# Folding SSM chunk states in bulk on GpSimd, and storing attention by quarter

## What was changed

DVE no longer folds in C1. GpSimd folds all even chunks in bulk at distances 1, 2, 4 and 8, with up to 32 chunks in an operation (`bulk`: a product, an addition, the crossed product, an addition), takes 7 sequential steps at distance 16, and unfolds at distances 8, 4, 2 and 1 in the same way. The carries of both directions are taken together. Each quarter of `acc16` has its own semaphore for its stores. DVE evicts bank 0 of both heads where ACT evicted the second head's. SyncE passes the barrier behind B later than it reports to it, and the users of the memory that `acc16` shares wait for the stores themselves.

```diff
+            e.wait_ge(bar, 5 * n_stage[name])
+
+        def stage_leave(e, name):
+            n_stage[name] += 1
+            e.drain().then_inc(bar, 1)
+
+        def stage_enter(e, name):
             e.wait_ge(bar, 5 * n_stage[name])
...
-        s_ao = sem("s_ao")
+        s_ao = [sem(f"s_ao{i}") for i in range(4)]
...
             acc16 = sb("acc16", [128, 2, SEG], F32, pb)
-            fh = sb("fh", [128, 2, 8, 16], F32, pb)
-            fq = sb("fq", [128, 2, 8, 16], F32, pb)
-            wos = [sb(f"wos{i}", [128, 1024], F32, pb) for i in range(2)]
+            fh = sb("fh", [128, 2, 32, 16], F32, pb)
+            APW = sb("APW", [128, 4, 2, 2, 32], F32, pb)
+            wos = [sb(f"wos{i}", [128, 512], F32, pb) for i in range(2)]
...
+        def evA_14(p, u, bank, h):
+            return 20 * p + 3 * u + (1 + h if bank == 0 else 3)
+
+        def evA_16(p, u, bank):
+            return 20 * p + 12 + 2 * u + bank + 1
...
+                if p == 3:
+                    stage_leave(e, "sync")
+                e.wait_ge(s_evA, 20 * (p + 1))
                 e.wait_ge(s_evD, 8 * (p + 1))
                 for u in range(4):
                     c0 = u * 1024
                     for h in range(2):
                         dn = 64 - h
                         e.dma_start(out=attn_s.ap()[2 * p + h, :, c0:c0 + 1024],
-                                    in_=acc16[64 * h:64 * h + 64, h, c0:c0 + 1024]).then_inc(s_ao, 16)
+                                    in_=acc16[64 * h:64 * h + 64, h, c0:c0 + 1024]).then_inc(s_ao[u], 16)
                         e.dma_start(out=den_s.ap()[2 * p + h:2 * p + h + 1, c0:c0 + 1024],
-                                    in_=acc16[dn:dn + 1, h, c0:c0 + 1024]).then_inc(s_ao, 16)
+                                    in_=acc16[dn:dn + 1, h, c0:c0 + 1024]).then_inc(s_ao[u], 16)
                 if p + 2 < 4:
                     i = p % 2
                     e.wait_ge(s_pvB, NG * (p + 1))
                     sp_b_kq(e, p + 2)
                     sp_b_v(e, p + 2)
-            e.wait_ge(s_ao, 1024)
+            stage_enter(e, "sync")
...
-                    if kind == "d14" and gi in BANK_END[kind]:
+                    if kind == "d14" and gi == 7:
                         e.wait_ge(s_pvB, m + 1)
-                        if p and gi == 5:
-                            e.wait_ge(s_ao, 256 * p)
-                        ev14(e, e.activation, 1, u, gi // 6, func=AF.Copy).then_inc(s_evC, 1)
+                        if p:
+                            e.wait_ge(s_ao[u], 64 * p)
+                        ev14(e, e.activation, 1, u, 1, func=AF.Copy).then_inc(s_evC, 1)
...
                         e.wait_ge(s_pvA, m + 1)
                         if p and gi == 5:
-                            e.wait_ge(s_ao, 256 * p)
+                            e.wait_ge(s_ao[u], 64 * p)
                         ev14(e, e.tensor_copy, 0, u, gi // 6).then_inc(s_evA, 1)
+                        if gi == 5:
+                            e.wait_ge(s_pvB, m + 1)
+                            ev14(e, e.tensor_copy, 1, u, 0).then_inc(s_evA, 1)
...
                 e.wait_ge(s_gown, v + 1)
-                even = bass.AP(Gx, 2 * 64 + q, [[129 * 64, 128], [32, 2], [128, 63]])
-                odd = bass.AP(Gx, (1 + 2 * dr) * 64 + q, [[129 * 64, 128], [32, 2], [128, 63]])
-                e.scalar_tensor_tensor(out=even, in0=odd, scalar=A32[:, 0, 0, q:q + 1], in1=even, op0=ALU.mult,
-                                       op1=ALU.add).then_inc(s_cmb, 1)
                 for i in range(3):
-                    if i == 1:
-                        e.wait_ge(s_cmb, v + 1)
-                        for comp in range(2):
-                            ev_ = bass.AP(Gx, 2 * 64 + 32 * comp + q, [[129 * 64, 128], [128, 63]])
-                            od_ = bass.AP(Gx, (1 + 2 * dr) * 64 + 32 * (1 - comp) + q, [[129 * 64, 128], [128, 63]])
-                            e.scalar_tensor_tensor(out=ev_, in0=od_, scalar=A32[:, 1, comp, q:q + 1], in1=ev_, op0=ALU.mult, op1=ALU.add)
...
+        LEVELS = (1, 2, 4, 8)
+        SCAN = 16
...
+            def power(lev, a, dr, n):
+                if lev == 0:
+                    return bass.AP(A32, a * 64 + 16 * dr, [[128, 128], [32, 2], [0, n], [1, 16]])
+                return bass.AP(APW, (lev - 1) * 128 + a * 64 + 16 * dr, [[4 * 128, 128], [32, 2], [0, n], [1, 16]])
+
+            def states(n, step, cnt, dr, swap=False):
+                return bass.AP(Gx, n * 64 + 16 * dr + (32 if swap else 0),
+                               [[129 * 64, 128], [-32 if swap else 32, 2], [64 * step, cnt], [1, 16]])
+
+            def bulk(lev, dst0, src0, step, cnt, dr):
+                t_ = fh[:, :, 0:cnt, :]
+                tt(t_, states(src0, step, cnt, dr), power(lev, 0, dr, cnt), ALU.mult)
+                tt(states(dst0, step, cnt, dr), t_, states(dst0, step, cnt, dr), ALU.add)
+                tt(t_, states(src0, step, cnt, dr, True), power(lev, 1, dr, cnt), ALU.mult)
+                tt(states(dst0, step, cnt, dr), t_, states(dst0, step, cnt, dr), ALU.add)
+
+            def pieces(cnt):
+                return [(i, min(32, cnt - i)) for i in range(0, cnt, 32)]
+
+            n_cast = 14
+
+            def cast():
+                nonlocal n_cast
+                if n_cast < 44:
+                    pool_cast(e, n_cast)
+                    n_cast += 1
+
             c_po.up(e.memset(cacc[:], 0.0))
+            for lev in range(4):
+                src = A32[:] if lev == 0 else APW[:, lev - 1, :, :, :]
+                own()
+                for a in range(2):
+                    c_po.up(e.tensor_tensor(out=ctm[a][:], in0=src[:, a, 1, :], in1=src[:, a, 1, :], op=ALU.mult))
+                    c_po.up(e.tensor_tensor(out=ctm[2 + a][:], in0=src[:, 0, 0, :], in1=src[:, 1, a, :], op=ALU.mult))
+                own()
+                for a in range(2):
+                    c_po.up(e.tensor_tensor(out=APW[:, lev, 0, a, :], in0=ctm[0][:], in1=ctm[1][:], op=ALU.subtract))
+                    c_po.up(e.tensor_tensor(out=APW[:, lev, 1, a, :], in0=ctm[2 + a][:], in1=ctm[2 + a][:], op=ALU.add))
+            for lev, s in enumerate(LEVELS):
+                for dr in range(2):
+                    for i0, cnt in pieces(64 // s - 1):
+                        n0 = 2 * s * (i0 + 1)
+                        bulk(lev, n0, n0 + (s if dr else -s), 2 * s, cnt, dr)
+                        cast()
...
-            for st in range(63):
+            for st in range(128 // SCAN - 1):
                 b2 = st % 2
-                dd = (128 - 4 * st) * 64 + 16
-                h_in = bass.AP(Gx, 2 * st * 64, [[129 * 64, 128], [32, 2], [dd, 2], [1, 16]])
-                h_sw = bass.AP(Gx, 2 * st * 64 + 32, [[129 * 64, 128], [-32, 2], [dd, 2], [1, 16]])
-                h_out = bass.AP(Gx, (2 * st + 2) * 64, [[129 * 64, 128], [32, 2], [dd - 256, 2], [1, 16]])
+                n_in, n_out = SCAN * st, SCAN * (st + 1)
...
-                if st % 2 == 1 and 14 + st // 2 < 44:
-                    pool_cast(e, 14 + st // 2)
-            for dr in range(2):
-                for k0 in range(0, 64, 8):
-                    src = (2 * k0 + 2 * dr) * 64 + 16 * dr
-                    f_in = bass.AP(Gx, src, [[129 * 64, 128], [32, 2], [128, 8], [1, 16]])
-                    f_sw = bass.AP(Gx, src + 32, [[129 * 64, 128], [-32, 2], [128, 8], [1, 16]])
-                    f_out = bass.AP(Gx, (2 * k0 + 1) * 64 + 16 * dr, [[129 * 64, 128], [32, 2], [128, 8], [1, 16]])
-                    own()
...
+            for lev, s in reversed(list(enumerate(LEVELS))):
+                for dr in range(2):
+                    for i0, cnt in pieces(64 // s):
+                        n0 = s * (2 * i0 + 1)
+                        bulk(lev, n0, n0 + (s if dr else -s), 2 * s, cnt, dr)
+                        cast()
+            while n_cast < 44:
+                cast()
...
         def sp_c3(e):
+            sp_uown(e, 1)
+            for u in range(4):
+                e.wait_ge(s_ao[u], 256)
             e.dma_start(out=dent[:], in_=bass.AP(den_s, 0, [[256, 128], [1, 256]])).then_inc(s_den, 16)
-            sp_uown(e, 1)
             for g in range(32):
...
                 if g == 8:
+                    for u in range(4):
+                        e.wait_ge(s_ao[u], 256)
                     e.dma_start(out=wglu_b[:], in_=w_glu.ap().rearrange("(kc p) n -> p kc n", p=128)).then_inc(s_wglu, 16)
```

More of the change, by code:

```diff
@@ L1016, in build @@
         dsk = sb("dsk", [128, 32], F32, psc)
-        A64 = sb("A64", [128, 2, 2, 32], F32, psc)
-        fillM = sb("fillM", [128, 32], F32, psc)
+        fillM = sb("fillM", [128, 160], F32, psc)
         with ExitStack() as pb:
@@ L1102, in sp_b @@
                     sp_b_v(e, 1)
-                e.wait_ge(s_evA, 16 * (p + 1))
+                if p == 3:
+                    stage_leave(e, "sync")
+                e.wait_ge(s_evA, 20 * (p + 1))
                 e.wait_ge(s_evD, 8 * (p + 1))
@@ L1153, in pe_b @@
```

(94 more changed lines are left out.)

## The program it belongs to

```python
DILATION_BRANCHES = ((128, 1), (512, 4), (2048, 16))

def _dilated_attention(q, k, v):
    ...
        for kp, vp, half, dil in branches:
            ...
            sc = jnp.where(valid[None, None], sc, -jnp.inf)
            m = jnp.max(sc, axis=-1, keepdims=True)
            p = jnp.exp(sc - m)
            den = jnp.sum(p, axis=-1, keepdims=True)
            o = jnp.einsum('bhqn,bqnhd->bqhd', p / den, vg.astype(jnp.float32))
    ...

def _s5_direction(ug, lam_re, lam_im, log_dt, b_re, b_im, c_re, c_im, reverse):
    ...
    elems = (jnp.broadcast_to(a_re, shape), jnp.broadcast_to(a_im, shape), bu_re, bu_im)
    _, _, h_re, h_im = lax.associative_scan(_complex_linear_combine, elems,
                                            reverse=reverse, axis=1)
    return (jnp.einsum('bsgp,gcp->bsgc', h_re, c_re)
            - jnp.einsum('bsgp,gcp->bsgc', h_im, c_im))
```

## Baseline

| what | value |
|---|---|
| time, median of 3 runs | 2385.22 us (2383.15 to 2392.51) |
| the profiled execution | 2385.03 us, span 2383.5 us |
| slowest and fastest core | 2383.5 and 2357.4 us |
| C1: first to last GpSimd mask product, last fold on DVE | 714.0 to 822.4, 836.5 us |
| SyncE's issues of the first attention loads | 817.0 to 841.5 us |
| B: first and last mask product of DVE | 843.9 and 1114.8 us |
| B: start of GpSimd's last unfold operation | 1121.0 us |
| B: last store of attention landed | 1129.8 us |
| C1, 780 to 810 us: DVE, PE, ACT, POOL busy | 30.0, 20.0, 13.3, 16.6 of 30 us |
| B, 1000 to 1050 us: DVE, PE, ACT, POOL busy | 41.6, 40.0, 45.1, 41.2 of 50 us |

### One profiled run, no edit

How to read it: one execution, slowest core, us unless ns; L and a number is a source line. 1 busy time by engine, 2 the same in 40 slices (tenths; PEclk the granted TensorE clock), 3 DMA queues, 4 the chain that set the end, 5 groups by cost and what they waited for, 6 DMA issues and landing times.

```text
span 2383.5 us, 38793 instructions; the slowest of 8 cores (2357.4 to 2383.5 us)
## 1 busy us (share of the span) xinstructions
PE 2040.7 (86%) x12178; PEld 1012.5 (42%) x12178; DVE 1254.7 (53%) x2132; ACT 1034.2 (43%) x1391; POOL 831.8 (35%) x1032
## 2 busy tenths in 40 slices
PE   1999948999976676575866999999999999999996
PEld 1555524444432344343542444444444444444442
DVE  5464357888878976677854324243432424343322
ACT  2676733433314477676633334233333434233311
POOL 0076890010316477887632112121121122121101
PEclk9999978999989998898887999999999999999998
DMA  8899874655786678884569545537272645624140
GB/s 281 259 317 310 297 238 158 197 175 173 219 233 204 180 176 176 196 171 112 143 168 201 151 100 177 142 109 199 67 192 71 208 111 167 152 98 148 58 149 35
DMA packets 244084, 412.21 MB, mean 173 GB/s; under 512 B 109136, under 2 KB 144208, under 8 KB 229616
## 3 DMA queue, kind: packets, MB, share of 16 engines
q1 hardware_dynamic: 218704, 307.08, 44.9%
q0 software_dynamic: 18992, 81.42, 12.1%
q10 hardware_dynamic: 6192, 21.22, 2.8%
HBM read 351.42 MB, written 88.08 MB: 184 GB/s over the span
## 4 chain that ended last, share of the span: by engine, by line
PE 58%; DVE 11%; issue 9%; POOL 8%; DMA 6%; ACT 4%; SPq 3%; DVEq 0%; ACTq 0%; POOLq 0%
PE ps_h L1904 26%; PE ps_h L1927 13%; PE ps_fr L1884 5%; PE pj_ps L747 4%; POOL t L591 3%; ACT pT L1182 2%; DVE t L938 2%; POOL XY L591 2%; DVE t L945 2%; DMA wam<-waT 2%; DVE pT L1218 2%; PE ps_acc L1161 1%; DMA W_s<-Wt 1%; PE ps_fr L1872 1%; PE ps_fr L1863 1%
## 5 line engine op out<-in xcount | busy, mean ns | idle before, releaser
L1904 PE MATMUL ps_h<-h2T,w 128*128 128x512 bf16 x2256 | 503.7, 381 | 5.1 <-ACT h2T L1999 4.7
L1826 POOL TENSOR_TENSOR sacc<-sacc,sqr 128x512 f32<-128x512 f32 x160 | 202.5, 1266 | 800.8 <-ACT sqr L1943 792.4
L1904 PEld LDWEIGHTS ps_h<-h2T,w 128*128 128x128 bf16 x2256 | 221.2, 98 | 282.3 <-issue 22.2
L2112 DVE TENSOR_TENSOR actT<-ps_h,silu 128x512 bf16<-128x512 f32 x176 | 121.7, 692 | 412.1 <-PE ps_h L1904 297.0
L1927 PE MATMUL ps_h<-actT,w_b 128*128 128x512 bf16 x1408 | 305.2, 379 | 0.0
L2017 ACT ACTIVATE silu<-ps_h 128x512 f32<-128x512 f32 x176 | 104.8, 596 | 382.2 <-PE ps_h L1904 381.9
L747 PE MATMUL pj_ps<-xn,win_b 128*128 128x512 bf16 x1088 | 252.0, 383 | 0.9 <-DVE vo L958 0.2
L1927 PEld LDWEIGHTS ps_h<-actT,w_b 128*128 128x128 bf16 x1408 | 137.8, 98 | 166.1
L1182 ACT ACTIVATE pT<-ps_s 128x1024 bf16<-128x1024 f32 x192 | 188.5, 1034 | 34.7 <-PE ps_s L1137 34.0
L1218 DVE TENSOR_TENSOR pT<-pT,maskT 128x1024 bf16<-128x1024 bf16 x192 | 145.8, 768 | 45.2 <-ACT pT L1182 40.6
L2134 DVE SCALAR_TENSOR_TENSOR xq<-ps_h,modc,xq 128x512 f32<-128x512 f32 x64 | 48.1, 751 | 222.3 <-PE ps_h L1927 222.3
(11 more groups left out here) (233 smaller groups left out, 3222.3 us busy)
## 6 DMA issues: line engine op xcount, KB each, us to landing
xt<-xothT SPq DMA_DIRECT2D x48, 1024.0 KB, 12.5
w<-w1b SPq DMA_DIRECT2D x141, 256.0 KB, 2.9
w<-w3b SPq DMA_DIRECT2D x141, 256.0 KB, 3.6
xt<-xaT SPq DMA_DIRECT2D x24, 1024.0 KB, 14.0
Uc<-Us SPq DMA_DIRECT2D x64, 256.0 KB, 4.0
xq<-xres POOLq DMA_DIRECT2D x8, 2048.0 KB, 10.9
y_out<-xq POOLq DMA_DIRECT2D x32, 512.0 KB, 6.2
wam<-waT ACTq DMA_DIRECT2D x30, 512.0 KB, 11.3
```

The costliest lines, as they stand in the source:

```text
L1826: e.tensor_tensor(out=sacc[i % 2][:], in0=sacc[i % 2][:], in1=sqr[g % 2][:], op=ALU.add).then_inc(s_add, 1)
L1904: i = e.matmul(out=h_bank(tt, 2 * j + wi)[:], lhsT=w13[k % NW][:, wi, kc, :], rhs=h2T[:, kc, :], start=(kc == 0), stop=(kc == 7))
L2112: e.tensor_tensor(out=actT[:, j, :], in0=h_bank(tt, 2 * j + 1)[:], in1=silu[k % 2][:], op=ALU.mult).then_inc(s_act, 1)
```

## A guess before measuring

Reductions were taken as bound by DVE, attention by DVE and GpSimd keeping each other waiting. Terms: -23 - 27 - 5 - 12 + 84 + 10 - 7 = +20, plus some 5 us, giving 2410 us, between 2368 and 2438.

## Measured

Slower: a run takes 0.91% more time than it did.

The kernel with the change takes 2411.27 us (median; 2405.67 us and up), 1.0091 times the kernel before, 95% interval 1.0075 to 1.0107: about 22 us slower. In its profiled execution the slowest core's span is 2408.3 us.

The account below looks back on a forecast made before the run.

Parts of the forecast that it names:

- the chunk reductions: Ahead of attention: without DVE's two folds each of 32 steps falls from 3.7 to about 2.8 us, 23 us won.
- The blocking term: Attention: one mask product passes per GpSimd operation of about 1024 elements; 48 groups take 3.0 us, not 1.25; 84 us lost.
- The rival: Attention: three pT buffers let two products through between GpSimd operations; loss about 30 us, time about 2357 us; chance faster 0.2.
- The waits for stores: Attention: evictions wait 36.4 us in all for the previous pair's stores; storing by quarter wins about 27 us back.
- groups behind GpSimd's end: Late attention, once GpSimd has finished: groups go a little faster, 7 us won.
- an eviction taken off ACT: Attention: the eviction moved off ACT wins a few us more, 5 us in the sum.
- the 16 operations of 480 and 512 elements: Attention: GpSimd's operations of about 500 elements, also alternating with mask products, lose 10 us more.
- GpSimd's own time: GpSimd has slightly more elements in all, some 5 us lost.
- the tail: Behind attention: the barrier no longer waits for the last stores, about 12 us won.

## Afterwards

### Why the prediction was right, and which of its terms were off

The forecast was 2410 us, 25 us above the 2385 us of the kernel before; measured were 2411 us and about 22 us, as the kernel before, run again beside the changed one, took 2388 us.

**The main cause.** GpSimd's operations over up to 1024 f32 elements, 2.3 us each, hold up DVE's mask product, which has two SBUF inputs, for almost their whole length, one product for each operation. With the same operations cut to one chunk each, the other chunks left unfolded, the kernel took 2350.91 us in place of 2411.27, and the time from the first to the last mask product fell from 324 to 270 us. With the same elements in operations of at most 512 it took 2383.64 us and that stretch 290 us, and with at most 256 elements the stretch was 262 us, so it is the length of an instruction and not the work in it. The gains elsewhere, 19 us in the chunk reductions, which no longer fold on DVE, and 12 us behind attention, do not make up for it.

The Trainium skill, page "SBUF — State Buffer", section "Who interferes with whom", says that a DVE instruction with two SBUF inputs contends with a GpSimd instruction that reads SBUF, by an exclusive lock, and that one with at most one SBUF input, outside the 2-port modes, does not. The trace agrees: 0.67 to 2.94 us for the mask product, 0.67 to 0.68 us for the evictions from PSUM.

**The blocking term, forecast 84 us, measured about 73.** The 48 operations of 992 or 1024 elements fill two stretches of 66 us each with 24 and 25 mask products counted. The changed kernel, core 3, by windows (us; busy us and count of PE, PEld, DVE and ACT, only of instructions that write or read `pT`, which for DVE is the mask product; PEclk, DMA share, GB/s):

```profile
832.00:898.00 66.00, 23.88 (x168) 16.30 (x168) 60.85 (x24) 25.64 (x26) 0.52 0.50 106
992.00:1058.00 66.00, 25.06 (x174) 16.88 (x171) 59.74 (x25) 25.58 (x26) 0.50 0.67 165
```

That is 132 us for 48 groups, 2.75 us each. Before, a group took (269 - 34) / 192 = 1.22 us with the waits for stores taken out, so 132 - 48 x 1.22 = 73 us are lost. The forecast had added the two durations, 2.35 + 0.67 = 3.0 us; the turns are shorter. The starts of the GpSimd operations are 2.7 us apart, where the shortest durations of the two, 2.33 and 0.67 us, add up to 3.0, so part of the two durations must overlap after all.

**One product for each operation, or two.** The rival had been that ACT, running ahead over three `pT` buffers, lets two products through at a time, for 2357 us. It did not: with 1024 elements the engines take strict turns. Nor does ACT run ahead: it waits 114.8 us for scores (34.0 before), since TensorE's next scores stand in its queue behind the `pT` product of a group before, for which TensorE waits 94.0 us for DVE (44.5 before).

**The waits for stores, forecast 27 us won: this step was mis-sized both ways.** ACT waited 30 to 37 us for stores before, by core, and 0 to 1.1 us in the changed kernel (DVE up to 2.5 us), which is slow enough for the stores to be done. But the other 144 groups go at (324 - 132) / 144 = 1.33 us, not faster than the 1.22 of before as forecast (7 us for groups behind GpSimd's end and 5 us for an eviction taken off ACT), and 16 us go back there. The windows of the mask product alone show where (core 3 of the changed kernel, us; busy us and count; PEclk, DMA share, GB/s):

```profile
900.00:915.00 15.00, 8.71 (x11) 0.88 0.29 54
...
944.00:961.00 17.00, 7.43 (x11) 0.90 0.96 179
961.00:972.00 11.00, 3.67 (x5) 0.68 0.90 172
...
1058.00:1100.00 42.00, 21.91 (x32) 0.89 0.33 59
1100.00:1150.00 50.00, 28.37 (x42) 1.00 0.71 166
```

Beside the operations of 480 elements a group takes 15 / 11 = 1.36 us; at this rate the 16 operations of 480 and 512 elements, forecast at 10 us, cost some 3 us. Between 944 and 972 us, with the DMA engines busy at 0.90 and more, 16 groups take 28 us, 8 us more than at 1.22 us each. Behind GpSimd's end a group takes 92 / 74 = 1.24 us, so nothing of the forecast 7 us came. One late transfer has a name: `w_o` comes in halves that are used 6 groups after their load is issued in place of 14: ACT waits for them 12.9 us on the slowest core and 5.6 us on the median one. With that lead restored the wait vanished, attention fell by 3 us and the time by some 4 us, with overlapping intervals. What the second eviction on DVE costs was not isolated. The stretch of 55 us more is by this 73 - 34 + 16, where the 16 is what the other two leave and no measurement of its own; the forecast had 84 - 27 - 2 us for the same three, also 55. That the two agree is luck.

**How much the stores by quarter are worth at full pace** the runs show as well, and it is less than I had thought. With the attention part of the change alone put into the kernel before, the span of the mask products fell by 13 us, and the time did not fall (1.0024, 0.9996 to 1.0053), as GpSimd then ended last. There the span went with ACT's wait for the `w_o` halves: 237 us on the core that waited 1.5 us, 256 to 265 us on the five that waited 14 to 18 us. So the shorter lead that came with the halves may have taken back a good part of what the stores gave; this kernel was not run with the longer lead. With the short operations and the longer lead of `w_o` the span fell by 7 us against before, with waits of 14.0 us for one store and 9.0 us for one load of values, and DMA engines 0.98 busy in the same wait on another core.

**GpSimd's own time, forecast 5 us more for slightly more elements: the premise and the sign were wrong.** Its scan, folds and unfolds go over 62208 elements a partition, by their shapes and counts, in place of 32512 (252 operations of 64 and 64 of 256). That is nearly twice as many, as GpSimd took over DVE's folds, and it ended 237 us behind the first mask product in place of 277. What fell is the number of operations, 108 in place of 316: each pays a fixed part, by an estimate from the shortest durations of 64 and 256 elements (0.317 and 0.717 us) about 0.18 us, and may wait for a mask product. The 252 operations of 64 elements took 131 us before, 0.52 us each, where the shortest took 0.32. And the carries, taken for both directions at once, take 19 us in place of 30. This is what let the tail of 12 us be won: attention, not GpSimd, ends the stage.

**The chunk reductions, forecast 23 us, measured 19. The tail, forecast 12 us, measured 12.** The steps of the reductions fell as forecast, by 30 us: from the first to the last state eviction of ACT it was 111 us before and is 81 us (slowest cores). But SyncE's issues of the first attention loads then trail further behind: TensorE's first scores wait 14.7 us for them in place of 7.7.

**The total was closer than its parts, and that is luck.** Against the forecast the blocking was 11 us less, the stores gave 7 us more, the rest of attention was 18 us worse, the reductions gave 4 us less, GpSimd's 5 us did not come, and the other stages, of which the forecast said nothing, grew by 6 us. These errors add up to +5 us: the median core lost 30 us. The slowest core stood 13 us above the median one before and 7 us in the changed kernel (2383.5 against 2370.7, 2408.3 against 2401.3), and so it lost 25 us in these two executions; by the ratio the kernel lost 22, 3 less than forecast.

### What to carry to other kernels

Bulk work put on GpSimd beside a DVE that multiplies two SBUF operands has a price by the length of one instruction: if DVE is on the path, cut GpSimd's operations until one is no longer than the slack of a DVE step, and stop where the fixed cost of more operations makes GpSimd end last (here 1024, 512 and 256 elements gave ratios of 1.0091, 0.9986 and 1.0153). Such a wait stands in no row of waits; look at the shortest and longest duration of one form, and compare with a form that reads PSUM. And before counting on a wait that a change removes, ask which engine or transfer would end last without it.

### What was not expected of the hardware

While the long operations ran, TensorE's clock was low. In the changed kernel, core 3, one bulk stretch and one behind GpSimd's end by windows (us; PE, PEld, DVE, ACT, POOL busy with counts; PEclk, DMA share, GB/s):

```profile
836.00:896.00 60.00, 34.42 (x292) 20.81 (x290) 60.00 (x30) 25.77 (x27) 57.48 (x28) 0.50 0.47 93
...
1080.00:1100.00 20.00, 15.17 (x203) 10.07 (x200) 18.48 (x30) 16.70 (x20) 0.00 (x0) 1.00 0.18 43
```

The granted clock was 0.50, the lower level of 1.2 GHz, while TensorE had 34.4 of 60 us of work and stood waiting for DVE, and 1.00 with 15.2 of 20 us. Over the whole kernel the mean fell from 0.953 to 0.931 (slowest cores), and with the operations cut to one chunk it was 0.941 to 0.956 by core. DVE is busy for all 60 us of the slow stretch, so the slower matmuls should cost little there; no run separates the two.

And GpSimd's operation lasts 2.27 us with 992 elements when it starts behind a cast (843.51 us) and 2.55 us when it follows another (845.92 us): the recorded duration grows by only about 0.3 us where a mask product of 0.67 us passes in between.
